# Forget-gate rows in four column groups of TensorE, folded by a 0/1 product, and moved behind the first query tiles

## Chip, cores and metric

The kernel runs on one core of a Trainium2 chip. The metric is the device time of one execution in microseconds (us), the median of several runs. All data is 32-bit floating point.

## What is computed

The program is two blocks behind each other. The first is a pre-norm transformer with two layers over 272 tokens (16 meta tokens and 256 real ones) and width 1024; the second is a longer block with two gated recurrences over the same 256 tokens. The change lies in the first block, in both layers. What matters of its reference:

```python
def mixer_sublayer(h, pre_g, ..., w_in, b_forget, ...):
    u = rms_norm(h, pre_g)
    z = jnp.einsum("bld,de->ble", u, w_in)
    q, k, v, f_logit, a_val, a_gate, sc_b, sc_c, sc_x = jnp.split(z, idx, axis=-1)
    log_f = jax.nn.log_sigmoid((f_logit + b_forget).astype(jnp.float32))
    ...
    y_attn = forgetting_attention(q.reshape(hs), k.reshape(hs), v.reshape(hs), log_f)
    # logit[t,s] = q_t.k_s / sqrt(Dh) + F[t] - F[s],  F = inclusive cumsum of log f
```

`q`, `k` and `v` have 512 columns each, `f_logit` has 8 (one for each head). All come from the same product of the normed input `u` with the matrix `w_in`.

## The kernel before

The kernel is written with one instruction stream for each engine and semaphores between them. Activations stand transposed: a feature of 128 lies on the 128 partitions, and the 272 tokens (`T1`) are the columns. So `u` is the tile `U`, eight blocks of 128x272. Weights come through four slots `W[0]` to `W[3]`, which SyncE (SP) loads in a fixed order with `load(r, ...)`: each load waits for `done[r]`, which TensorE raises when it has last used the slot, and raises `land[r]` when it has landed. Sums of TensorE stand in eight PSUM banks; a bank is taken with `take(b)`, which waits for `free[b]`, and whoever has read it raises `free[b]`.

The order of work in the attention part of a layer, with line numbers of the profile:

- `first_group` (L929 to L949) multiplies the value and gate columns of the convolution branch, in slots 1 and 2, with the input before it is scaled by the norm. VectorE's `scaled` (L2567) then makes `U` block by block (L2573, semaphore `us`), four blocks, two bank evictions (L2579), four blocks, two evictions.
- In layer 0 TensorE turns some rows of the second block's context (`context_tiles`, L746 and L759) at this place.
- `forget_rows` (L793 to L800, called at L982) multiplies slot 3, which holds the 8 forget columns (SP, L616), with `U`: eight steps whose stationary operand has 8 columns, into `bank[4][0:8]`. It is the first work on `U`, so each of its steps waits for its block of `U`.
- `slot_fm` (L775, matmuls at L786) for slots 0, 1, 2, 3: the eight query and key tiles. Slot r writes banks 2(r%2) and 2(r%2)+1.
- Then the first value rows (L1002, L996), the scores of the last 16 queries (L1075), the scores of the heads (L1018, L1019), and the rest of the attention with the two other branches between.

ScalarE (ACT, L1913 to L1933) follows: a sigmoid for the convolution branch (L1915), the forget rows with their bias out of the bank (L1917, into `FX`), a table load, then Abs, Exp and Ln (L1922, L1924, L1926, into `FT`, semaphore `f_act`), and only then the evictions of the query and key tiles (`heads`, L1930 and L1931). VectorE runs the 31 taps of the causal convolution (L2770, L2772); before tap 10 it waits for `f_act` and makes the cumulative sum of the forget logs (L2760 to L2764, semaphore `f_ready`). GpSimd (POOL) then sends that sum by two DMAs into the key tiles (L1750, L1751), where the scores use it. VectorE reads the first scores (L2779) behind the last tap.

`SEL` is a 128x8 tile of zeros and ones that VectorE makes once near the start (L2525): row p has its one in column c where p is c, 32+c, 64+c or 96+c. It already serves another part of the kernel.

Of the kernel before, what the change touches and what calls it, by code (L numbers as in the profile page):

```python
# [10 lines left out]
ACT = mybir.ActivationFunctionType  # L11
AX_X = mybir.AxisListType.X

P = 128
D = 1024
KD = D // P
META = 16
SEQ = 256
T1 = META + SEQ
LAYERS = 2  # L20
HEADS = 8
DH = 64
# [235 lines left out]
def first_and_second_block(nc, a, out):  # L258
# [4 lines left out]
    with ctx:  # L263
        def sb(name, shape, dt=F32):
            return ctx.enter_context(nc.sbuf_tensor(name, shape, dt))

        S = Semaphores(lambda name: ctx.enter_context(nc.semaphore(name)))
        bank = [ctx.enter_context(nc.psum_tensor(f"bank{b}", [P, 512], F32)) for b in range(8)]

        W = [sb(f"W{r}", [P, SK, SW]) for r in range(SLOTS)]
# [5 lines left out]
        SEL = sb("SEL", [P, 8])  # L277
# [67 lines left out]
        QA = cut(HEADS, T1)  # L345
# [15 lines left out]
        FT = cut(T1)  # L361
# [167 lines left out]
        w_in = a["w_in"].rearrange("l (k p) n -> l p k n", p=P)  # L529
# [5 lines left out]
        COL = dict(q=0, k=512, v=1024, f=1536, val=A0, gate=A0 + 256, sc_b=A0 + 512, sc_c=A0 + 768, sc_x=A0 + 1024)  # L535
# [23 lines left out]
        def _(eng):  # L559
            p = Count(eng, places)  # L560
# [7 lines left out]
            def context_rows():  # L568

                for dst, src in ((XC[:, 0, :], ctxt[0:P, :]), (XC[:, 1, :], ctxt[P:2 * P, :]),  # L570
                                 (CR[0:KD, :], a["c_2"].rearrange("a (t p) -> (a t) p", p=P)),
                                 (CR[KD:2 * KD, :], a["c_ctx_2"].rearrange("(t p) -> t p", p=P))):
                    eng.dma_start(dst, src).then_inc(S.ctx_in, p.inc(S.ctx_in, 16))

            def load(r, src, dst=None):

                eng.wait_ge(S.done[r], p.next(S.done[r]))
                k, n = src.shape[1], src.shape[2]
                eng.dma_start(W[r][:, 0:k, 0:n] if dst is None else dst, src).then_inc(S.land[r], p.inc(S.land[r], 16))

            def strip(w, c, k0=0, k=KD, n=SW):
                return w[:, k0:k0 + k, bass.ds(c, n)] if not isinstance(c, int) else w[:, k0:k0 + k, c:c + n]
# [22 lines left out]
            for l in range(LAYERS):  # L605
                if l == 0:
                    p.skip(S.done[0])

                def cols(t, c, n=SW, k0=0, k=KD):
                    return t[bass.ds(l, 1), :, k0:k0 + k, c:c + n].rearrange("a p k n -> (a p) k n")  # L610

                load(1, cols(w_in, COL["val"]))
                if l == 0:
                    eng.wait_ge(S.x_in, p.now(S.x_in))
                load(2, cols(w_in, COL["gate"]))
                load(3, cols(w_in, COL["f"], HEADS))  # L616
                if l == 0:
                    context_rows()
                load(0, cols(w_in, COL["q"]))
                load(1, cols(w_in, COL["q"] + SW))  # L620
                load(2, cols(w_in, COL["k"]))
                load(3, cols(w_in, COL["k"] + SW))
                load(0, cols(w_in, COL["v"]))
                load(1, cols(w_in, COL["sc_c"]))
                load(2, cols(w_in, COL["sc_x"]))
                load(3, cols(w_in, COL["v"] + SW))
                load(0, cols(w_in, COL["sc_b"]))
                eng.dma_start(W[0][:, KD:KD + 2, :], cols(pw, 0, k=2)).then_inc(S.land[0], p.inc(S.land[0], 16))

                for n in range(4):  # L630
                    load((2 + n) % 4, strip(w_ada, (l * 4 + n) * SW))
                p.skip(S.done[1])
                for c, r in enumerate((2, 3, 0, 1)):
                    load(r, cols(w_out, c * SW))

                def up(r, c):

                    for rr, base in ((r, 0), (r + 1, FF)):
                        load(rr, w_up[bass.ds(l, 1), :, :, bass.ds(base + c, SW)].rearrange("a p k n -> (a p) k n"))

                for i in range(5):
                    up(2, i * (2 * SW))
                    if i == 0:
                        parameters2() if l else load_parameters(eng, p, 1)
                    up(0, i * (2 * SW) + SW)
                up(2, 10 * SW)
                for i in range(2):
                    for j in range(2):
                        for half in range(2):
                            load(2 * j + half, w_down[bass.ds(l, 1), :, half * SK:(half + 1) * SK,  # L650
                                                      bass.ds(i * (2 * SW) + j * SW, SW)]
                                 .rearrange("a p k n -> (a p) k n"))
# [67 lines left out]
        def _(eng):  # L720
            p = Count(eng, places)
# [6 lines left out]
            mm = eng.matmul  # L728

            def take(b):  # L730
                eng.wait_ge(S.free[b], p.next(S.free[b]))
# [58 lines left out]
            def u1(kk):  # L790
                return U[:, kk, 0:T1]

            def forget_rows():  # L793

                eng.wait_ge(S.land[3], p.next(S.land[3], 16))
                take(4)
                for kk in range(KD):
                    eng.wait_ge(S.us, p.now(S.us) - (KD - 1 - kk))
                    last = mm(bank[4][0:HEADS, 0:T1], W[3][:, kk, 0:HEADS], u1(kk), start=kk == 0, stop=kk == KD - 1)
                last.then_inc(S.done[3], p.inc(S.done[3]))  # L800

            def seven_products(chain, kt, w, slots, left, right, sums, ready=(1, 0, 0), tokens=(0, 0, 0, 0), halves=None, swap=False):

# [167 lines left out]
            for l in range(LAYERS):  # L971
# [7 lines left out]
                    context_tiles()  # L979
                p.leave(f"mixed{l}")  # L980
                p.skip(S.us, KD)
                forget_rows()  # L982
                for r in (0, 1, 2, 3):
                    slot_fm(r, u1, T1)

                def values(r, i):
# [85 lines left out]
                for odd in range(2):  # L1072
                    for pair in range(HEADS // 2):
                        rows, j = slice(32 * pair, 32 * pair + 32), 2 * pair + odd
                        last = mm(bank[6][rows, 0:T1], QC[:, j, rows], KA[:, j, :], start=odd == 0, stop=odd == 1, skip_group_check=True)  # L1075
# [12 lines left out]
                for g in range(0, P, 32):  # L1088
                    last = mm(bank[6][g:g + 32, 2 * P:3 * P], SPX[:, 2 * P:2 * P + 32], ident[:, :], start=True, stop=True,
                              skip_group_check=True)  # L1090
# [24 lines left out]
                for t in range(2):  # L1115
                    take(2 + t)
                    for kk in range(2):
                        last = mm(bank[2 + t][:, 0:T1], W[0][:, KD + kk, t * P:(t + 1) * P], CS[:, kk, :], start=kk == 0, stop=kk == 1)
# [23 lines left out]
                for r, t in tiles:  # L1142
                    for k in HK[6:]:
                        last = out_step(r, t, k)
# [147 lines left out]
            for c in range(2):  # L1292
                cc = slice(c * SEQ, (c + 1) * SEQ)
                for k in range(KD):
                    eng.wait_ge(S.u, p.next(S.u))
                    last = mm(bank[5][0:104, cc], W[3][:, k, 0:104], U[:, k, cc], start=k == 0, stop=k == KD - 1, skip_group_check=True)
# [333 lines left out]
            for k in (6, 7):  # L1630
                eng.wait_ge(S.hsq, p.next(S.hsq))
                last = mm(bank[4][:, 0:SEQ], mean_d[:, :], SQ[:, k, 0:SEQ], start=False, stop=k == 7)
# [191 lines left out]
        def _(eng):  # L1824
            p = Count(eng, places)
            for b in range(8):
                p.skip(S.free[b])
            act = eng.activation
# [21 lines left out]
            def tile(r, t, fn, tiles=2, sem=S.order_act):  # L1850

                b = 2 * (r % 2) + t
                if t == tiles - 1:
                    eng.wait_ge(S.done[r], p.next(S.done[r]))
                else:
                    eng.wait_ge(S.half[r], p.next(S.half[r]))
                fn(bank[b]).then_inc(sem, p.inc(sem))
                eng.wait_ge(sem, p.now(sem))
                eng.sem_inc(S.free[b], 1)
# [35 lines left out]
            for l in range(LAYERS):  # L1895
# [5 lines left out]
                if l == 0:  # L1901
                    p.skip(S.tr_full, 6)
                    for n, (t, half) in enumerate((t, half) for t in range(2) for half in range(2)):
                        b, c = 5 + n % 3, SEQ + t * P
# [9 lines left out]
                eng.wait_ge(S.ag, p.next(S.ag))  # L1914
                act(AG[:, :, :], AG[:, :, :], ACT.Sigmoid).then_inc(S.gate, p.inc(S.gate))  # L1915
                eng.wait_ge(S.done[3], p.next(S.done[3]))
                act(FX[0:HEADS, :], bank[4][0:HEADS, 0:T1], ACT.Identity, bias=PLs[l][0:HEADS, C_BF:C_BF + 1]).then_inc(S.order_act, p.inc(S.order_act))  # L1917
                eng.wait_ge(S.order_act, p.now(S.order_act))
                eng.sem_inc(S.free[4], 1)
# [6 lines left out]
                act(FT[0:HEADS, :], FT[0:HEADS, :], ACT.Ln, bias=1.0).then_inc(S.f_act, p.inc(S.f_act))  # L1926
                eng.wait_ge(S.f_act, p.now(S.f_act))

                def heads(dst, m, b, scale):
                    act(dst[0:DH, 2 * m, :], b[0:DH, 0:T1], ACT.Copy, scale=scale)  # L1930
                    return act(dst[DH:P, 2 * m + 1, :], b[DH:P, 0:T1], ACT.Copy, scale=scale)  # L1931

                for m in range(4):  # L1933
                    tile(m // 2, m % 2, lambda b: heads(QA, m, b, -DH ** -0.5), sem=S.qk_in if m == 3 else S.order_act)
                for m in range(4):
                    tile(2 + m // 2, m % 2, lambda b: heads(KA, m, b, 1.0), sem=S.qk_in if m == 3 else S.order_act)
# [105 lines left out]
                for n, r in enumerate((2, 3, 0, 1)):  # L2042
                    for t in range(2):
                        m = 2 * n + t
# [54 lines left out]
                for n in range(4):  # L2099
                    j = 2 * (n % 2)  # L2100
                    snapshots(n % 2, T1 // 2, SNL[:, n % 2], (j, j + 1))
                    for t in range(2):
                        m = 2 * n + t
# [195 lines left out]
            for i in range(PAIRS):  # L2299
# [9 lines left out]
                for h in range(2):  # L2309
                    r = slice(DH * h, DH * h + DH)  # L2310
# [1173 lines left out]
```

## Time and profile before

| what | value |
|---|---|
| median of 3 runs | 1980.59 us (1980.49 to 1982.06) |
| the profiled execution, its own time | 1983.45 us |
| span of its records | 1981.7 us |
| TensorE (PE) busy | 1953.0 us, 99% |
| VectorE (DVE) busy | 1244.5 us, 63% |
| ScalarE (ACT) busy | 570.0 us, 29% |
| GpSimd (POOL) busy | 218.1 us, 11% |
| granted TensorE clock, mean | 0.997 |

The rows come from one profiled execution. "Busy" is the time in which an engine had an instruction; the records of TensorE overlap, since matmuls are pipelined, so that the distance from one record to the next, and not the duration of one, is what a matmul costs in a stream. The chain of waits is the way back from the last instruction of the kernel to the first, at each step to what released it; a piece of it names an engine, a line and its number of instructions, and its length is time that the kernel really spent.

### The profile page before, as it was taken

How to read it: one execution, taken by the hardware profiler on the slowest of the kernel's cores; microseconds unless marked ns; L12 is line 12 of the kernel's file. 1: busy time of each engine (PE TensorE's matmuls, PEld its weight loads, DVE VectorE, ACT ScalarE, POOL GpSimd, SP SyncE). 2: the span in 40 equal slices, each digit the busy share in tenths (PEclk: the TensorE clock that was granted, in tenths of full speed). 3: DMA queues.
4: the chain of work that ended last, by engine and by line, in shares of the span. 5: the costliest groups of instructions: out<-in, count | busy, mean ns of one | idle time of the engine just before them, and what ended most of it. 6: DMA issues, size and time to landing. Idle time of an engine off the chain costs nothing.

```text
span 1981.7 us, 31216 instructions
## 1 busy us (share of the span) xinstructions
PE 1953.0 (99%) x12471; PEld 1760.4 (89%) x12471; DVE 1244.5 (63%) x2521; ACT 570.0 (29%) x1371; POOL 218.1 (11%) x267
## 2 busy tenths in 40 slices
PE   8999999999999999999999999999999999999998
PEld 7878999977799998888888888888888889999998
DVE  5525987572378866899769455343456666766664
ACT  3343332224533313111110013322343323132212
POOL 5110340312014200000000001001212100000000
PEclk9999999999999999999999999999999999999999
DMA  6354554443545542555545446332222224545552
GB/s 195 96 180 140 169 176 150 123 150 106 179 149 167 185 139 80 183 167 164 167 150 162 132 118 189 102 103 89 86 64 64 78 72 149 169 132 169 171 176 81
DMA packets 274874, 273.61 MB, mean 138 GB/s; under 512 B 11022, under 2 KB 272378, under 8 KB 274730
## 3 DMA queue, kind: packets, MB, share of 16 engines
q1 hardware_dynamic: 272920, 267.65, 42.3%
q0 software_dynamic: 1216, 3.32, 0.6%
q8 instruction: 99, 1.62, 0.4%
q10 hardware_dynamic: 594, 0.65, 0.1%
q14 instruction: 45, 0.37, 0.1%
HBM read 270.38 MB, written 1.08 MB: 137 GB/s over the span
## 4 chain that ended last, share of the span: by engine, by line
PE 93%; DVE 3%; ACT 1%; DMA 1%; issue 1%; POOL 0%; DVEq 0%; SPq 0%; ACTq 0%; POOLq 0%
PE bank L808 51%; PE bank L1282 8%; PE bank L786 8%; PE bank L1463 5%; PE bank L937 3%; PE bank L1512 3%; PE bank L1563 2%; PE bank L1002 1%; PE bank L1447 1%; PE bank L1052 1%; PE bank L1525 1%; PE bank L1011 1%; PE bank L1199 1%; PE bank L1193 1%; PE bank L773 0%
## 5 line engine op out<-in xcount | busy, mean ns | idle before, releaser
L808 PE MATMUL bank<-arena,SQ 128*128 128x136 f32 (+2 forms) x2176 | 341.4, 308 | 0.4 <-ACT arena L1878 0.4
L808 PEld LDWEIGHTS bank<-arena,SQ 128*128 128x128 f32 x2176 | 307.0, 191 | 17.6 <-ACT arena L1878 0.6
L808 PE MATMUL bank<-arena,W 128*128 128x136 f32 (+2 forms) x1824 | 272.6, 301 | 2.7 <-issue 2.1
L808 PEld LDWEIGHTS bank<-arena,W 128*128 128x128 f32 x1824 | 247.6, 191 | 15.3 <-issue 4.1
L1878 ACT ACTIVATE H<-bank 128x128 f32<-128x128 f32 (+1 forms) x260 | 82.3, 317 | 536.8 <-PE bank L808 536.8
L808 PE MATMUL bank<-U,W 128*128 128x136 f32 (+2 forms) x1296 | 194.6, 303 | 0.0
L808 PEld LDWEIGHTS bank<-U,W 128*128 128x128 f32 x1296 | 176.4, 191 | 10.9 <-issue 2.9
L786 PE MATMUL bank<-U,W 128*128 128x272 f32 (+1 forms) x576 | 133.1, 392 | 1.2 <-ACT U L2157 0.7
L2979 DVE SCALAR_TENSOR_TENSOR W<-W,CC 128x256 f32<-128x256 f32 x280 | 128.3, 483 | 7.0
L786 PEld LDWEIGHTS bank<-U,W 128*128 128x128 f32 x576 | 109.0, 190 | 24.4 <-issue 2.3
L808 PE MATMUL bank<-arena 128*128 128x136 f32 (+1 forms) x1024 | 124.1, 278 | 0.0
L808 PEld LDWEIGHTS bank<-arena 128*128 128x128 f32 x1024 | 120.6, 191 | 0.0
L1282 PE MATMUL bank<-W,U 128*128 128x256 f32 (+1 forms) x512 | 100.5, 355 | 0.0
L808 PE MATMUL bank<-U,SQ 128*128 128x136 f32 (+2 forms) x608 | 98.2, 304 | 0.0
L1878 ACT ACTIVATE arena<-bank 128x136 f32<-128x136 f32 x176 | 49.2, 280 | 169.0 <-PE bank L808 168.7
L1282 PEld LDWEIGHTS bank<-W,U 128*128 128x128 f32 x512 | 86.8, 190 | 11.5 <-issue 2.0
L808 PEld LDWEIGHTS bank<-U,SQ 128*128 128x128 f32 x608 | 85.9, 191 | 4.1
L1775 POOL TENSOR_TENSOR SQ<-W 128x512 f32<-128x512 f32 x32 | 40.8, 1274 | 268.0 <-PE bank L808 268.0
L1819 POOL TENSOR_TENSOR W<-W 128x512 f32<-128x512 f32 x32 | 41.7, 1304 | 255.4 <-PE bank L1463 173.0
L2878 DVE SCALAR_TENSOR_TENSOR arena<-arena,PL 128x270 f32<-128x270 f32 x72 | 61.8, 859 | 2.6
L1795 POOL DMA_DIRECT2D gate_rows<-arena x4 | 2.1, 540 | 541.6 <-ACT arena L2260 541.6
L937 PE MATMUL bank<-arena,W 128*128 128x272 f32 x256 | 60.3, 394 | 1.4 <-ACT arena L1868 1.4
(446 smaller groups left out, 3123.3 us busy)
## 6 DMA issues: line engine op xcount, KB each, us to landing
W<-in_ffn_w_up_dram SPq DMA_DIRECT2D x44, 1024.0 KB, 5.1
W<-in_ffn_w_in_dram SPq DMA_DIRECT2D x44, 1024.0 KB, 5.1
W<-in_ada_w_dram SPq DMA_DIRECT2D x36, 1024.0 KB, 7.2
W<-in_mix_w_in_dram SPq DMA_DIRECT2D x36, 1024.0 KB, 5.4
W<-in_w_in_dram SPq DMA_DIRECT2D x22, 1024.0 KB, 5.3
W<-in_ffn_w_down_dram SPq DMA_DIRECT2D x16, 1408.0 KB, 6.4
W<-in_ffn_w_out_dram SPq DMA_DIRECT2D x16, 1408.0 KB, 6.2
W<-in_w_out_dram SPq DMA_DIRECT2D x8, 1024.0 KB, 8.2
```

Source lines behind the costliest of these rows:

```text
L786: last = mm(bank[b][0:m, 0:n], W[r][:, kk, t * P:t * P + m], rhs(kk), start=kk == 0, stop=kk == k - 1)
L808: last = mm(o, a(k), b[:, k], start=not adds and k == 0, stop=k == kt - 1, skip_group_check=True)
L937: return mm(bank[2 * (r % 2) + t][:, c0:c0 + n], W[r][:, k, t * P:(t + 1) * P], rhs(k), start=k == 0, stop=k == KD - 1, skip_group_check=True)
L1282: last = mm(o, x, y, start=i == 0, stop=i == n - 1 and bias is None, skip_group_check=True)
L1463: ins = mm(o, x, y, start=clear and k == 0, stop=k == 3, skip_group_check=True)
L1512: last = mm(bank[b][:, c:c + SW], tok(k), W[r][:, k, :], start=k == 0, stop=k == KD - 1, skip_group_check=True)
L1563: last = mm(o, x, y, start=True, stop=True, skip_group_check=True)
L1775: eng.tensor_tensor(WS[n % 2][:, 0], part(1, 0), part(1, 1), ALU.add).then_inc(S.order_pool, p.inc(S.order_pool))
L1819: eng.tensor_tensor(WSR[o], x, y, op).then_inc(S.wsum, p.inc(S.wsum))
L1878: act(sn[:, i, :], bank[b][:, c:c + w], ACT.Copy).then_inc(S.snap, p.inc(S.snap))
L2878: stt(CZ[:, i, 2:], Z[:, g % 2, i, 0:T1 - 2], w(0), CZ[:, i, 2:], ALU.mult, ALU.add).then_inc(sem, p.inc(sem))
L2979: ins = stt(o, x, c, o, ALU.mult, ALU.add) if k else ts(o, x, c, None, ALU.mult)
```

## The change

The forget columns are computed at another place and in another shape.

- The load of slot 3 takes 32 columns from the first forget column on, and not 8. The 24 others belong to the next matrix and are not used.
- The first query tile comes first on TensorE, and its steps now wait for the blocks of `U`.
- The forget columns follow. Step kk writes partitions 32(kk%4) to 32(kk%4)+31 of bank 4, so that steps 0 to 3 begin four sums in four column groups and steps 4 to 7 end them. `done[3]` is raised behind them.
- ScalarE copies the whole bank (128x272) into `FT`, frees bank 4, and evicts the first query tile.
- TensorE does the second query tile, then one product with `SEL` as the stationary operand and `FT` as the moving one: it adds the four partial sums into `bank[4][0:8]`.
- ScalarE then goes on as before with bias, table load, Abs, Exp and Ln, and evicts the second query tile and the others behind that.

```diff
-                load(3, cols(w_in, COL["f"], HEADS))
+                load(3, cols(w_in, COL["f"], 32))
...
-            def forget_rows():
+            def first_query_tile():
+
+                eng.wait_ge(S.land[0], p.next(S.land[0], 16))
+                take(0)
+                for kk in range(KD):
+                    eng.wait_ge(S.us, p.now(S.us) - (KD - 1 - kk))
+                    last = mm(bank[0][:, 0:T1], W[0][:, kk, 0:P], u1(kk), start=kk == 0, stop=kk == KD - 1)
+                last.then_inc(S.half[0], p.inc(S.half[0]))
+
+            def second_query_tile():
+
+                take(1)
+                for kk in range(KD):
+                    last = mm(bank[1][:, 0:T1], W[0][:, kk, P:2 * P], u1(kk), start=kk == 0, stop=kk == KD - 1)
+                last.then_inc(S.done[0], p.inc(S.done[0]))
+
+            def forget_parts():
 
                 eng.wait_ge(S.land[3], p.next(S.land[3], 16))
                 take(4)
                 for kk in range(KD):
-                    eng.wait_ge(S.us, p.now(S.us) - (KD - 1 - kk))
-                    last = mm(bank[4][0:HEADS, 0:T1], W[3][:, kk, 0:HEADS], u1(kk), start=kk == 0, stop=kk == KD - 1)
+                    g = 32 * (kk % 4)
+                    last = mm(bank[4][g:g + 32, 0:T1], W[3][:, kk, 0:32], u1(kk), start=kk < 4, stop=kk >= 4, skip_group_check=True)
                 last.then_inc(S.done[3], p.inc(S.done[3]))
+
+            def forget_fold():
+
+                take(4)
+                mm(bank[4][0:HEADS, 0:T1], SEL[:, :], FT, start=True, stop=True).then_inc(S.gf_full, p.inc(S.gf_full))
...
-                forget_rows()
-                for r in (0, 1, 2, 3):
+                first_query_tile()
+                forget_parts()
+                second_query_tile()
+                forget_fold()
+                for r in (1, 2, 3):
                     slot_fm(r, u1, T1)
...
                 eng.wait_ge(S.done[3], p.next(S.done[3]))
+                act(FT, bank[4][:, 0:T1], ACT.Copy).then_inc(S.order_act, p.inc(S.order_act))
+                eng.wait_ge(S.order_act, p.now(S.order_act))
+                eng.sem_inc(S.free[4], 1)
+
+                def heads(dst, m, b, scale):
+                    act(dst[0:DH, 2 * m, :], b[0:DH, 0:T1], ACT.Copy, scale=scale)
+                    return act(dst[DH:P, 2 * m + 1, :], b[DH:P, 0:T1], ACT.Copy, scale=scale)
+
+                tile(0, 0, lambda b: heads(QA, 0, b, -DH ** -0.5))
+                eng.wait_ge(S.gf_full, p.next(S.gf_full))
                 act(FX[0:HEADS, :], bank[4][0:HEADS, 0:T1], ACT.Identity, bias=PLs[l][0:HEADS, C_BF:C_BF + 1]).then_inc(S.order_act, p.inc(S.order_act))
...
-                for m in range(4):
+                for m in range(1, 4):
                     tile(m // 2, m % 2, lambda b: heads(QA, m, b, -DH ** -0.5), sem=S.qk_in if m == 3 else S.order_act)
```

## Rows read from the trace of the kernel before

**Rows 1.** The page: engines, and the chain of waits by engine.

```profile
PE 1953.0 (99%) x12471; PEld 1760.4 (89%) x12471; DVE 1244.5 (63%) x2521; ACT 570.0 (29%) x1371; POOL 218.1 (11%) x267
...
PE 93%; DVE 3%; ACT 1%; DMA 1%; issue 1%; POOL 0%; DVEq 0%; SPq 0%; ACTq 0%; POOLq 0%
```

**Rows 2.** Chain of waits, layer 0: start, length (us), engine, line, records.

```profile
33.97 3.76 PE bank L799 x16
37.73 29.53 PE bank L786 x128
67.26 3.45 PE bank L1002 x16
70.72 1.05 PE bank L1075 x16
71.77 0.42 PE bank L1018 x2
```

**Rows 3.** Chain of waits, layer 1, the same place.

```profile
408.54 0.45 DVE U L2573
...
409.04 2.00 PE bank L799 x8
411.04 29.53 PE bank L786 x128
```

**Rows 4.** Chain of waits, layer 0, further on.

```profile
78.56 1.00 PE bank L996 x16
79.57 0.37 PE bank L1087 x2
...
84.48 0.22 PE bank L1018 x2
...
89.79 7.33 PE bank L786 x32
...
117.52 2.03 PE bank L1118 x8
```

**Rows 5.** Timeline, ACT and DVE, layer 0: start, length, engine, line, [idle before].

```profile
37.77 0.48 ACT L1917 ACTIVATE arena<-bank,PL 8x272 f32<-8x272 f32 x1 [0.35 <-PE bank L799]
38.35 1.28 ACT L1834 ACT_TABLE_LOAD   x1
...
40.57 0.43 ACT L1926 ACTIVATE arena<-arena 8x272 f32<-8x272 f32 x1
41.70 0.39 ACT L1930 ACTIVATE arena<-bank 64x272 f32<-64x272 f32 x1 [0.70 <-PE bank L786]
...
47.75 0.29 DVE L2760 TENSOR_SCALAR arena<-arena 8x272 f32<-8x272 f32 x1
...
49.28 19.99 DVE L2772 SCALAR_TENSOR_TENSOR arena<-arena,PL 128x272 f32<-128x272 f32 x42
```

**Rows 6.** Timeline, ACT and DVE, layer 1.

```profile
411.73 0.46 ACT L1917 ACTIVATE arena<-bank,PL 8x272 f32<-8x272 f32 x1
...
414.50 0.43 ACT L1926 ACTIVATE arena<-arena 8x272 f32<-8x272 f32 x1
...
422.14 0.29 DVE L2760 TENSOR_SCALAR arena<-arena 8x272 f32<-8x272 f32 x1
...
423.68 19.94 DVE L2772 SCALAR_TENSOR_TENSOR arena<-arena,PL 128x272 f32<-128x272 f32 x42
```

**Rows 7.** Windows of 1 or 2 us: busy by engine, PEclk, DMA share, GB/s.

```profile
20.00:21.00 1.00, 1.00 (x6) 0.84 (x5) 0.00 (x0) 0.00 (x0) 0.80 (x3) 1.00 0.00 0
...
392.00:394.00 2.00, 2.00 (x10) 1.66 (x9) 2.00 (x7) 1.87 (x7) 0.00 (x0) 1.00 0.00 0
```

**Rows 8.** Chain of waits behind the attention, layer 0, then layer 1.

```profile
125.92 0.59 ACT arena L1885
...
493.85 1.91 PE bank L894 x32
495.75 0.02 issue
495.77 8.53 DMA W<-in_w_out_dram
```

**Rows 9.** Chain of waits: products that begin behind a wait or another shape.

```profile
387.28 0.70 PE bank L916 x2
387.97 0.47 PE bank L918 x2
```

More of the change, by code:

```diff
@@ L1927, in _ @@
                 eng.wait_ge(S.f_act, p.now(S.f_act))
-                def heads(dst, m, b, scale):
-                    act(dst[0:DH, 2 * m, :], b[0:DH, 0:T1], ACT.Copy, scale=scale)
-                    return act(dst[DH:P, 2 * m + 1, :], b[DH:P, 0:T1], ACT.Copy, scale=scale)
-                for m in range(4):
+                for m in range(1, 4):
                     tile(m // 2, m % 2, lambda b: heads(QA, m, b, -DH ** -0.5), sem=S.qk_in if m == 3 else S.order_act)
```

## The prediction

> **What bounds the kernel now.** I read the page first. TensorE is busy 99% of the span, and the chain of waits runs 93% through it [rows 1]. So a matmul that is taken away counts, unless something else was waiting close behind. The question is then local: is TensorE the limit at the forget rows, and until the next place where it waits for somebody? The chain of waits answers that in both layers. In layer 0 the 16 records of the forget rows (L799) stand in the chain with 3.76 us, and the 128 records of the eight query and key tiles follow at once with 29.53 us, then the value rows and the last queries' scores [rows 2]. In layer 1 the chain comes out of VectorE, which makes block 4 of `U` at 408.54; only the last four steps of L799 are in it, 2.00 us, and the same 29.53 us follow [rows 3]. From there it is TensorE without a gap up to 125.7 in layer 0 and 495.8 in layer 1; the pieces that stand there then, an eviction by ScalarE in one layer and a weight load in the other, are both started by TensorE's own last product [rows 8], so they move with it.
>
> **Prices.** A steady 128-column step on 272 tokens: 32 records took 7.33 us, 0.229 us each [rows 4]; a tile of 16 is 3.66 us. The forget rows took 3.76 us for 16 records though they have only 8 columns: the time goes by moving columns, and 0.10 is what their entry costs [rows 2]. Behind them the 128 records of L786 took 29.53 us, where 128 x 0.229 is 29.31: leaving the narrow shape costs about 0.20. So the forget rows cost 3.76 + 0.20 = 3.96 us a layer.
>
> For the four column groups the trace has a row of the very shape: L1075, 16 records of 32 columns on 272 tokens, eight steps that go round four groups, took 1.05 us, entry included [rows 2]. L996, the same on 256 tokens, took 1.00 [rows 4]. Leaving: the two records of L1018 behind L1075 took 0.42, against 0.22 at the steady place [rows 2, 4], so 0.20; behind L996 it is 0.37 against 0.22, 0.15 [rows 4]; L1118, 8 records behind a 64-column shape, took 2.03 against 1.83, 0.20 again [rows 4]. I take 1.05 + 0.20 = 1.25 us.
>
> The fold is two records on 272 tokens with 8 stationary columns: 2 x 0.229 = 0.46, entry 0.10 as at L799, leaving 0.20: 0.76 us. It isn't in the trace as such. From below it is bounded by 0.46 + 0.15 = 0.61, were its entry free; from above by L916, two records that began cold behind a wait and took 0.70 where L918 beside it took 0.47 [rows 9], and with entry and leaving 1.00.
>
> A word on the skill. The rows show that a change of shape costs 0.10 going in and 0.15 to 0.20 coming out [rows 2, 4]. The Trainium skill, page "TensorEngine Tiling (Array Packing)", section "Key Properties", says that changing the tiling mode drains TensorE, and that different tiles run in parallel. The rows agree with both. The first speaks against this change, which has two narrow stretches where there was one; it is in the sum at the rows' price, so the sum is the same with or without the page.
>
> **The sum.** Layer 0, from 33.97 to the end of the key tiles. Before: 3.76 + 29.53 = 33.29 us [rows 2]. After: the first query tile 3.66, with 0.10 for its beginning as L799 had it; the groups 1.25; the second query tile 3.66; the fold 0.76; six tiles left, 96 x 0.229 = 21.98. Together 31.41, so 1.88 us less.
>
> Layer 1, from 409.04, where block 4 of `U` is there. Before: 2.00 + 29.53 = 31.53 [rows 3]. After: four steps of the first query tile, 2.00 as now and up to 0.10 more, because the weight load of 128 columns that stands bare behind the wait is longer; then 1.25, 3.66, 0.76 and 21.98. That is 29.65 to 29.75, so 1.78 to 1.88 less; I take 1.83. The sum is 3.7 us. The profiled span of 1981.7 becomes 1978.0, its own time of 1983.45 becomes 1979.7, and the median of 1980.59 becomes 1976.9. With the bounds above (fold 0.61 or 1.00, leaving 0.15 or 0.20 at two places, groups 1.00 or 1.05) each layer saves 1.5 to 2.2, and the kernel 3.1 to 4.3.
>
> **What I cost at nothing, and what hides it.**
> - The query load. Slot 0 is now needed one product earlier, at 33.97 and at 406.7. DMA traffic had ended by 20 us and by 392 us [rows 7], 14 us before.
> - The wider load of slot 3, 128 KB for 32 KB. Behind it on SP's queue stand the context rows and the query load, which have the same 14 us. The refill of slot 3 waits for `done[3]`, 1.2 us later than now; that key strip is used six tiles, 22 us, later.
> - ScalarE's added copy, 128x272 out of PSUM, about the 0.48 of L1917 [rows 5]. It starts at about 39.0 in layer 0, when the groups end; the fold asks for it at 42.6, and the second query tile lies between. Behind the copy stand the eviction of the first query tile, ready in time, and bank 0 isn't needed before the first key tile.
> - The new wait of ScalarE for the fold. Queued behind it: bias, table load, Abs, Exp, Ln, and all evictions from the second query tile on. In layer 0 the fold ends at 33.97 + 3.76 + 1.25 + 3.66 + 0.56 = 43.2; L1917 starts 5.5 us later than its 37.77, and Ln ends at 41.0 + 5.5 = 46.5. VectorE asks for it at 47.75 [rows 5]: 1.2 us are left. In layer 1 the fold ends at 409.04 + 2.00 + 1.25 + 3.66 + 0.56 = 416.5, 4.8 us later than 411.7; Ln ends at 419.7, VectorE asks at 422.1 [rows 6]: 2.4 us are left. Bank 1, evicted behind Ln, is needed only by the second key tile, over 5 us on.
> - What is late next. VectorE ends its taps at 49.28 + 19.99 = 69.3 in layer 0, and 423.68 + 19.94 = 443.6 in layer 1 [rows 5, 6]; that doesn't move. It reads the scores of L1075, which end at 71.8 [rows 2] and would end at 69.9; in layer 1 they end at 445.1 and would end at 443.2. So in layer 1 VectorE comes 0.4 us late. TensorE has 3.5 us of value rows before it asks for anything that hangs on this, so it costs nothing; it would once the gain of a layer passed some 3 us.
>
> **Rivals.**
> 1. More than the sum, a gain above 4.3. It needs the switches to be cheaper in the new place, for instance entry and leaving hidden by the queue of weight loads, 0.3 us at four places. All rows of narrow shapes show them bare. It would give 1975.7.
> 2. The gain is partly given back. The two waits behind the attention (5.8 us by ScalarE, 8.53 by a DMA [rows 8]) are started by TensorE, but the DMA of layer 1 shares its queues with the loads ahead of it. If those are the real limit, layer 1 keeps nothing: 1980.6 - 1.9 = 1978.7. Against it: those loads are released by TensorE too.
> 3. The groups don't overlap, since they write one bank and stream the same `U`. Then 16 records cost 3.76 + 0.20 as now, and the fold comes on top: 2 x 0.76, 1982.1. Against it stands L1075, with one bank too. It decides as soon as the groups take over 3.0 us.
> 4. Slower outright: ScalarE's chain comes late for VectorE. It decides when Ln ends over 1.2 us later than worked out in layer 0 (2.4 in layer 1): VectorE's taps stand, then the scores' minima, then TensorE at the second statistics product. To cost more than the gain it must be late by about 1.2 + 0.6 + 3 us in layer 0; an eviction queue as late as 7 us would give 1980.6 - 3.7 + 2 x 4 = 1984.9. Nothing on ScalarE is that long: its longest item here is the table load of 1.28.
>
> **How the numbers follow.** The forecast, 3.1 to 4.3 us saved, has 0.72; rival 1 has 0.07, rival 2 0.13, rival 3 0.03, rival 4 0.05. A measurement of this kernel can tell about 0.2%, 4.0 us, from no change, and the forecast lies just under that line: of its 0.72 some 0.28 lie above it. Faster by over 0.2% is then 0.28 + 0.07 = 0.35; slower is rival 4 with 0.05; within is the rest, 0.60. The median itself spread by 1.6 us over three runs, which I add: the range goes from 1975.4 (the upper bound of the gain, and some spread) to 1979.7 (rival 2, and some spread).
>
> **What would show it.** In the chain of layer 0, the first query tile 3.76, the groups near 1.05 at about 37.7, the second query tile 3.86 with the leaving cost in it, the fold near 0.56 at about 42.6, and the value rows beginning at 65.4 for 67.26. VectorE's L2760 must stay at 47.75 and 422.1; an idle time named L1926 before it speaks for rival 4. L2779 must wait 0.7 us for L1075 in layer 0 and not at all in layer 1. The groups at over 3 us would be rival 3. A gain at the value rows that is gone behind the weight load of 495.8 would be rival 2. The prediction is wrong if the fold costs over 1 us, or if the difference at the value rows doesn't reach the end.

## The result, and the profile after

The changed kernel took 1986.19 us (median of 18 runs, 1982.97 to 1989.38), the kernel before 1981.88 us (18 runs, 1980.3 to 1983.91). The ratio is 1.0022, with a 95% interval of 1.0014 to 1.0029: slower by 4.3 us, where 3.7 us faster were forecast. The median lies 6.5 us above the upper end of the range. The profiled execution of the changed kernel took 1984.51 us, its span is 1982.8.

The chain of waits of the changed kernel, layer 0 first (start and length in us, engine, line, records). Lines have moved: L799 is now the first query tile, L815 the four groups, L806 the second query tile, L821 the fold, L786 the six other tiles, L1026 the value rows.

```profile
32.09 0.23 PE bank L759
32.32 0.74 issue
33.06 3.91 PE bank L799 x16
36.97 1.05 PE bank L815 x16
38.02 3.86 PE bank L806 x16
41.88 0.56 PE bank L821 x2
42.44 22.20 PE bank L786 x96
64.64 3.45 PE bank L1026 x16
```

From the end of L759 to the value rows it is 32.32 us, for 33.29 before [rows 2]. So layer 0 did gain, 0.97 us. What was computed for each product is there to a few hundredths: groups 1.05, second tile 3.86, fold 0.56. But 0.74 us of "issue", idle time with no releaser that the profile could name, stand ahead of L799.

The same stretch in layer 1:

```profile
401.41 2.75 PE bank L958 x12
404.16 3.77 issue
407.93 6.93 PE bank L799 x16
414.86 1.05 PE bank L815 x16
415.92 3.86 PE bank L806 x16
419.78 0.56 PE bank L821 x2
420.33 22.20 PE bank L786 x96
442.53 3.45 PE bank L1026 x16
```

Here are the two losses: 3.77 us idle, and 6.93 us for a tile that takes 3.9. From the statistics (the two records that average the squares for the norm, which end at 401.41) to the value rows it is 41.12 us, for 36.53 before. Before, the chain at this place ran through VectorE, and the forget rows were at work meanwhile [rows 3]. Windows of 1 us in the changed kernel say why the tile is slow (busy of PE, PEld, DVE, ACT, POOL, then PEclk, the granted clock, then DMA share and GB/s):

```profile
406.00:407.00 1.00, 0.00 (x0) 0.00 (x0) 1.00 (x4) 0.00 (x0) 0.00 (x0) 1.00 1.10 378
407.00:408.00 1.00, 0.07 (x1) 0.10 (x1) 0.85 (x4) 0.00 (x0) 0.00 (x0) 0.62 1.09 347
408.00:409.00 1.00, 1.00 (x3) 0.77 (x4) 0.36 (x1) 0.46 (x1) 0.00 (x0) 0.50 1.10 352
...
413.00:414.00 1.00, 1.00 (x4) 0.72 (x3) 0.96 (x3) 0.00 (x0) 0.00 (x0) 0.50 0.00 0
414.00:415.00 1.00, 1.00 (x8) 0.55 (x10) 0.96 (x3) 0.00 (x0) 0.00 (x0) 0.97 0.00 0
```

TensorE stood idle, the granted clock went from 1.00 to 0.50 (2.4 to 1.2 GHz) late in that idle time, and it stayed there for nearly all of the tile. And VectorE at that time (timeline; L2609 are its evictions of the convolution branch):

```profile
405.92 1.50 DVE L2603 TENSOR_TENSOR U<-arena,RS 128x272 f32<-128x272 f32 x4
407.33 1.02 DVE L2609 TENSOR_TENSOR arena<-bank,RS 128x272 f32<-128x272 f32 x2
```

The first of the two evictions of 407.33 reads bank 0 and frees it; L799 starts at 407.93. The first query tile is summed in bank 0. The gate columns, which `first_group` put in slot 2, stand in banks 0 and 1, and `scaled` frees these last of all, behind the eight blocks of `U`. Before the change the forget rows, in bank 4, lay between, and nobody saw that wait. That the idle time is this wait is so far a reading of the code and of two times that lie close together; the experiments test it.

### The profile page after: what moved, and what is told of

Its sections match the earlier page's. It is cut to its first block, busy times and chain, and to the rows that moved or that the text cites. A ratio compares the mean times of both kernels' runs of the same rounds, so it can differ in the third digit from the quotient of the medians.

```text
span 1982.8 us, 31228 instructions
## 1 busy us (share of the span) xinstructions
PE 1948.9 (98%) x12475; PEld 1757.2 (89%) x12475; DVE 1245.1 (63%) x2521; ACT 570.9 (29%) x1373; POOL 217.7 (11%) x267
## 4 chain that ended last, share of the span: by engine, by line
PE 90%; DVE 5%; DMA 1%; ACT 1%; issue 1%; POOL 0%; SPq 0%; DVEq 0%; ACTq 0%; POOLq 0%
PE bank L829 50%; PE bank L1306 8%; PE bank L786 7%; PE bank L1487 5%; PE bank L958 3%; PE bank L1536 2%; PE bank L1587 1%; PE bank L1026 1%; PE bank L1471 1%; PE bank L1076 1%; PE bank L1549 1%; PE bank L1035 1%; PE bank L1217 1%; PE bank L1223 1%; DVE arena L2908 1%
## 5 line engine op out<-in xcount | busy, mean ns | idle before, releaser
L829 PEld LDWEIGHTS bank<-U,W 128*128 128x128 f32 x1296 | 176.4, 191 | 10.9 <-issue 2.9
L786 PE MATMUL bank<-U,W 128*128 128x272 f32 (+1 forms) x512 | 118.4, 392 | 1.2 <-ACT U L2187 0.7
L786 PEld LDWEIGHTS bank<-U,W 128*128 128x128 f32 x512 | 96.8, 190 | 21.9 <-issue 2.3
```

The lines of the kernel that those rows point to most:

```text
L786: last = mm(bank[b][0:m, 0:n], W[r][:, kk, t * P:t * P + m], rhs(kk), start=kk == 0, stop=kk == k - 1)
L829: last = mm(o, a(k), b[:, k], start=not adds and k == 0, stop=k == kt - 1, skip_group_check=True)
```

## The experiments

**Theory A.** The first query tile waits for bank 0; the granted clock falls in the idle time and costs as much again. **Theory B.** It waits for the query strip's landing, or for TensorE's own instructions. **Theory C.** The groups, the fold, ScalarE's wait or the new order cost more than their rows. All ratios below are against the kernel before, with the changed kernel at 4.3 us slower.

**The first query tile in bank 7.**

```diff
-                take(0)
+                take(7)
...
-                    last = mm(bank[0][:, 0:T1], W[0][:, kk, 0:P], ...)
+                    last = mm(bank[7][:, 0:T1], W[0][:, kk, 0:P], ...)
...
-                tile(0, 0, lambda b: heads(QA, 0, b, -DH ** -0.5))
+                eng.wait_ge(S.half[0], p.next(S.half[0]))
+                heads(QA, 0, bank[7], -DH ** -0.5).then_inc(S.order_act, p.inc(S.order_act))
+                eng.wait_ge(S.order_act, p.now(S.order_act))
+                eng.sem_inc(S.free[7], 1)
```

> The changed kernel, with the first query tile summed in bank 7, which nobody holds at that time, and evicted by ScalarE from there; all else as changed. Theory A (the first query tile waits for bank 0, which VectorE frees only after all blocks of U and the eviction of the first gate tile, 4.5 us idle in the two layers, and the granted clock falls in layer 1 behind the longer idle time): the 0.74 and 3.77 us ahead of L799 are gone but for the wait for block 4 of U, its 16 records in layer 1 take 3.7 to 4.0 us at clock 1.0 where they took 6.93, and the kernel is 3.3 to 4.0 us faster than before. Theory B (the wait is for the landing of the query strip, or for instructions of TensorE): the idle time stays, 3.8 us in layer 1, and the kernel is some 4 us slower than before. Theory C (the groups or the fold cost more than their rows): faster than before by under 2 us.

Measured: 1979.14 us (11 runs), ratio 0.9982 (0.9973 to 0.9990), 3.1 us faster than before and 7.1 faster than the changed kernel. A bank's number alone does it, though the gain is a little under the 3.3 to 4.0 us expected. Its chain in layer 1:

```profile
406.75 0.45 DVE U L2606
407.20 0.04 issue
407.25 2.10 PE bank L799 x8
409.35 1.05 PE bank L815 x16
410.40 3.87 PE bank L806 x16
414.26 0.56 PE bank L821 x2
414.82 22.20 PE bank L786 x96
437.02 3.45 PE bank L1026 x16
```

That is the prediction's sum, piece by piece: the last four steps behind block 4 of `U` at 2.10 (2.00 to 2.10 forecast), and the rest at its price. Theory B falls, since the same instructions use the same query strip here, and earlier: the first half of the tile (timeline) begins 2.6 us behind the statistics of layer 1, which end at 402.24, where the changed kernel's began 6.5 us behind them.

```profile
404.82 2.00 PE L799 MATMUL bank<-U,W 128*128 128x272 f32 x8
```

Of theory C nothing is left but 0.6 us of the 3.7, and 0.53 us of that stand ahead of L799 in layer 0; the run with bank 4 below tests whether that is ScalarE freeing bank 7 late.

**The idle time of layer 1 filled.** 16 products of two constants, in a bank that nobody reads, ahead of the first query tile.

```diff
+                if l:
+                    take(7)
+                    keep_busy(bank[7][:, 0:P], 16)
+                    eng.sem_inc(S.free[7], 1)
                 first_query_tile()
```

> The changed kernel, with 16 products of 128x128 constants (32 records, about 3.5 us, into bank 7, not used) ahead of the first query tile in layer 1. They fill the idle time and add no work behind it. Theory A with the clock as the second half of the loss: the first query tile still starts at about the same place behind VectorE's eviction, but at clock 1.0, with 3.9 us for 6.93; the time falls by about 3 us against the changed kernel, to before plus 0.5 to 1.5 us, and the spread of the runs (6.4 us for the changed kernel, 3.6 for before) falls to about that of before. Without the clock's part: no change against the changed kernel, before plus 4 us, spread as there.

Measured: 1986.77 us (11 runs), ratio 1.0016 (1.0007 to 1.0025). By the median that is a miss: no gain. The 11 runs lie in two groups, five from 1982.27 to 1982.97 and six from 1986.77 to 1987.72. The profiled execution (1987.72 us) is of the upper one, and its chain shows that the step in question came out as expected, and what happened elsewhere. First layer 0, then layer 1:

```profile
35.35 5.59 PE bank L799 x16
...
408.12 3.57 PE bank L773 x32
411.69 0.20 issue
411.89 3.91 PE bank L799 x16
```

With the idle time filled, the tile of layer 1 took 3.91 us. But in layer 0 TensorE had stood idle for 1.66 us in this execution, not 0.74, and the clock fell behind that idle time, some way into the tile (it averages 0.84 from 36 to 37 us and is 0.50 after it): 5.59 us for 3.91. So the next kernel fills both.

**The idle time of both layers filled.**

```diff
+                take(4)
+                keep_busy(bank[4][:, 0:P], 16 if l else 8)
+                eng.sem_inc(S.free[4], 1)
                 first_query_tile()
```

> The changed kernel with constant products (not used) ahead of the first query tile in both layers, 8 in layer 0 (1.8 us) and 16 in layer 1 (3.5 us). With the filling in layer 1 alone the runs fell into two groups, 1982.3 to 1983.0 and 1986.8 to 1987.7 us, and the profile of the second group had the low clock in layer 0 behind an idle time of 1.66 us. If that low clock makes the second group, it is gone here: all runs between before plus 0.5 and before plus 3 us, median before plus 1.6 (the wait itself in layer 1, and up to 1.0 us by which the 8 products outlast the wait in layer 0). If the second group has another cause, half of the runs stay 4 us above the others.

Measured: 1983.54 us (11 runs, 1982.53 to 1987.09), ratio 1.0009 (1.0000 to 1.0018), 1.5 us slower than before, where 1.6 were expected. Nine of the 11 runs lie below 1984.5 and two above 1986, so the upper group is nearly gone. The changed kernel with its idle time filled by useless work is 2.7 us faster than with none: that part of the loss is the clock. The chains of layer 1 give the same division, from the statistics to the value rows: 34.78 us with bank 7, where neither wait nor low clock stands, 38.10 here and 41.12 in the changed kernel, so 3.3 us for the wait and 3.0 for the clock. The two runs above 1986 us, which the expectation excluded, stay unexplained.

**The new order alone.** The old forget rows with 8 columns, the first query tile ahead of them, in bank 0. The waits for the blocks of `U` go over to the query tile (the two new functions are those of the changed kernel, and are not printed).

```diff
-                    eng.wait_ge(S.us, p.now(S.us) - (KD - 1 - kk))
...
-                forget_rows()
-                for r in (0, 1, 2, 3):
+                first_query_tile()
+                forget_rows()
+                second_query_tile()
+                for r in (1, 2, 3):
                     slot_fm(r, u1, T1)
```

> The kernel before, with only the order changed: first query tile (bank 0, waiting for the blocks of U), then the forget rows with 8 columns as before, then the second query tile and the rest. No groups, no fold, ScalarE as before. Theory A: the same waits of about 0.7 and 3.8 us and the same low clock in layer 1 as in the changed kernel, and the forget rows at 3.96 us a layer for 2.01: before plus 4.3 plus 3.9, so about 8 us slower than before. If the loss came from the groups, the fold or ScalarE's added wait, this kernel would be equal to before within 1 us.

Measured: 1987.07 us (6 runs), ratio 1.0027 (1.0016 to 1.0039), 5 us slower than before; 8 were expected. Its chain in layer 1 (L814 are the forget rows):

```profile
406.13 3.77 issue
409.91 5.59 PE bank L799 x16
415.50 3.76 PE bank L814 x16
```

The same 3.77 us of idle time with neither groups nor fold in the kernel: it comes with the order. The sum missed by about 3 us. I had taken the clock's price as fixed, and here the tile took 5.59 for 6.93, which is 1.3 us of it. The rest isn't shown; it comes from six runs of a kernel whose runs spread by 5.4 us.

**The new order alone, with bank 7.** As the last, with the first query tile in bank 7.

> The kernel before with the new order alone (first query tile, forget rows with 8 columns, second query tile), the first query tile in bank 7. Theory A: without the wait for bank 0 the order costs nearly nothing: 0.5 us in layer 0, where ScalarE's context evictions free bank 7 late, and 0.1 to 0.2 us a layer for the longer bare weight loads; before plus 0.5 to 1.0 us. The difference to the run with groups and bank 7 (3.1 us faster than before) is then what groups and fold are worth, 3.6 to 4.1 us. A theory by which the place of the forget rows matters in itself has this kernel slower than before by 2 us or more.

Measured: 1983.03 us (11 runs), ratio 1.0004 (0.9995 to 1.0013), 1.0 us above before, which the interval doesn't tell from no change. The order costs nearly nothing once the bank is free. Against the kernel with groups and bank 7 it is 3.9 us: that is what groups and fold are worth, and the prediction's prices gave 2 x 1.95.

**The groups at the old place.** The four groups wait for the blocks of `U`, the first query tile follows in bank 0.

```diff
                 take(0)
                 for kk in range(KD):
-                    eng.wait_ge(S.us, p.now(S.us) - (KD - 1 - kk))
...
                 take(4)
                 for kk in range(KD):
+                    eng.wait_ge(S.us, p.now(S.us) - (KD - 1 - kk))
...
+                forget_parts()
                 first_query_tile()
-                forget_parts()
```

> The changed kernel, with the four groups at the old place ahead of the first query tile: they wait for the blocks of U into bank 4, and the first query tile stays in bank 0. The forget rows of before were 3.8 us long and covered VectorE's eviction of bank 0; the groups are 1.05 us. Theory A: layer 0 gains about 1.4 us; in layer 1 the groups end with block 7 of U at 410.4 (places of before) and bank 0 is free at 410.5, so the tiles end 0.2 us later than before: in sum 1.0 to 1.5 us faster than before, if the gaps of under 2 us each leave the clock at 1.0. If it falls there too, up to 3 us more, so 1 to 2 us slower than before.

Measured: 1980.49 us (11 runs), ratio 0.9991 (0.9982 to 1.0000), 1.7 us faster. About half of the gain is left by the medians, though the interval reaches to no change: the groups are shorter than the forget rows were, so TensorE stands in gaps between the blocks of `U` where it used to work. In layer 1 the chain from the statistics to the value rows took 36.98 us for 36.53 before, nothing gained; in layer 0, between the same places, 36.98 for 38.16, so 1.2 us gained. No low clock stands at either place in its profile.

**The wait alone.** The kernel before, with one line more.

```diff
             def forget_rows():
 
+                eng.wait_ge(S.free[0], p.now(S.free[0]) + 1)
                 eng.wait_ge(S.land[3], p.next(S.land[3], 16))
```

> The kernel before, with one wait added and nothing else: TensorE waits for bank 0 to be free ahead of the forget rows, and not behind them. Theory A, the wait alone makes the loss: layer 1 begins the forget rows at 410.5 instead of 406.7 (places of before) and ends its tiles 3.2 us later at full clock, layer 0 0.8 to 1.7 us later, so before plus 4.0 us in the best runs; with the low clock behind the idle time up to 5 us more, median before plus 6 to 8. A theory by which the loss lies in the new products or in the new order has this kernel at before plus 1 us or less, since VectorE frees the bank at 410.5, before the forget rows of before ended.

Measured: 1988.58 us (5 runs, 1985.91 to 1991.89), ratio 1.0034 (1.0021 to 1.0047), 6.6 us slower, and 3.9 in the best run, both as expected. Neither order nor products are changed here. Its chain in layer 1 names what the changed kernel's called "issue":

```profile
409.32 1.50 DVE U L2574 x4
410.82 0.36 DVE arena L2580
411.18 0.03 issue
411.21 0.03 DVEq L2582
411.24 0.04 issue
411.28 5.52 PE bank L800 x16
```

The chain goes through the last four blocks of `U`, then through VectorE's eviction of bank 0, to TensorE. From the end of the statistics to the value rows it is 41.5 us for 36.5.

**The changed kernel twice more**, one execution each.

> The changed kernel once more, to see how far the price of the same idle time varies between executions. If the low clock behind the idle time of layer 1 varies in length, the 16 records of L799 there take anything between 3.9 and 7 us, and a fall in layer 0, where the idle time is 0.7 or 1.7 us, comes only with the longer of the two. If it is fixed, they take 6.9 us again.

> As for the look before: the changed kernel again, the length of L799's 16 records in both layers is what is read.

Measured: 1988.51 and 1987.46 us. The first one's chain in layer 0:

```profile
35.63 1.99 issue
37.63 3.91 PE bank L799 x16
```

The second one's, layer 0 and layer 1:

```profile
33.89 1.66 issue
35.55 5.59 PE bank L799 x16
...
408.34 3.78 issue
412.12 5.59 PE bank L799 x16
```

The idle time of layer 1 is the same to 0.01 us in all three executions, and the tile behind it took 6.93, 6.69 and 5.59 us. The idle time of layer 0 was 0.74, 1.99 and 1.66, and the tile behind it took 3.91, 3.91 and 5.59: the longest idle time had no low clock behind it. So the wait is fixed in layer 1 and varies in layer 0, and the clock's price varies in both. That fits the spread of 6.4 us over the changed kernel's 18 runs, of which one has a profile.

**Bank 4 for the first query tile, bank 7 for groups and fold.**

```diff
-                take(0)
+                take(4)
...
             def forget_parts():
-                take(4)
+                take(7)
...
             def forget_fold():
-                take(4)
+                take(7)
```

(Products and ScalarE's reads name the banks in the same way.)

> The changed kernel with the first query tile in bank 4 and the groups and the fold in bank 7: in layer 0 bank 4 is free at once, and bank 7 by the time the groups want it. Against the run with the query tile in bank 7 the 0.53 us ahead of L799 in layer 0 go: 3.5 to 3.7 us faster than before, faster than both kernels. If that gap has another cause, the result is as for bank 7, 3.1 us faster.

Measured: 1978.41 us (11 runs), ratio 0.9984 (0.9975 to 0.9992), 3.6 us faster than before and the fastest of all by the median. Its chain in layer 0:

```profile
35.44 0.23 PE bank L759
35.67 3.86 PE bank L799 x16
39.54 1.05 PE bank L815 x16
```

The gap ahead of L799 is gone. From there to the value rows it is 31.54 us for 33.29 before, and in layer 1, from the statistics, 34.77 for 36.53: 1.75 and 1.76 us gained, where the sum said 1.88 and 1.83. The run is 0.7 us below the one with bank 7 by the medians, and 0.5 when each is taken against its own runs of before. That agrees with the 0.53 but is within the intervals; it is the chain that shows it.

## Why the prediction was wrong

**What bounds the kernel: right, and read too narrowly.** The chain did run through TensorE at this place. But I took from it that whatever TensorE did first could start when the forget rows had.

**The prices: right.** Groups 1.05, leaving 0.20, second tile 3.86, fold 0.56 and 0.20 behind it: the chain of the changed kernel shows each. The fold is the one operation that wasn't in the trace, and the row of nearest shape, L799 with its 8 columns, gave its time.

**The step that failed** is the first item of "What I cost at nothing": "The query load. Slot 0 is now needed one product earlier". I asked whether the weights had landed, which they had, and not whether the bank was free. A product has three things to wait for: its stationary operand, its moving operand, and the bank. The item on the copy even names bank 0, but only for its next user. The front part says that slot r writes banks 2(r%2) and the next, and that VectorE's two last evictions are behind all of `U`. Slots 0 and 2 share banks 0 and 1; slot 2 held the gate columns. The trace of before had the times too, in rows that the prediction doesn't use, VectorE's timeline in layer 0 and layer 1:

```profile
35.03 1.01 DVE L2579 TENSOR_TENSOR arena<-bank,RS 128x272 f32<-128x272 f32 x2
...
409.96 1.02 DVE L2579 TENSOR_TENSOR arena<-bank,RS 128x272 f32<-128x272 f32 x2
```

Two evictions in 1.02 us, so bank 0 is free near 410.5. With that the sum of layer 1 reads: 410.5 + 3.86 for the whole tile, in place of 2.00 to 2.10 from 409.04. That is 3.2 us more, for 1.83 forecast as gain. In layer 0 the bank is free near 35.5, 1.5 us behind the 33.97 at which the tile was to begin, for 1.88 forecast as gain (0.74 us in the changed kernel's first profile, 1.66 and 1.99 in the others). Both together make an estimate of about 1 us slower in place of 3.7 faster, before a word on the clock; the kernel with its idle time filled measured 1.5 us slower.

**The step moved past a queue.** The forget rows were not only work. They had been placed where the one bank pair was still held, and they wrote another bank. I did ask of each of ScalarE's and VectorE's waits what was queued behind it, but not of the wait that the moved tile brought along itself.

**The clock: not in the prediction at all.** The profile of before had granted clocks below 1 only near the start (0.83 from 10 to 20 us), near 1180 us (0.66 over 10 us) and at the end. The new idle time on TensorE had a second price, which no row near it showed in advance. Here filling the idle time was worth 2.7 us of the changed kernel's median.

**The rivals.** Rival 4, slower because VectorE waits for ScalarE's chain, had the sign, and its wait did come, but it cost nothing. In layer 0 of the profiled execution Ln ended 0.4 us ahead of VectorE's question (1.2 forecast; the 0.74 of idle time took most of the difference). In layer 1 VectorE waited (timeline; L1960 is Ln, L2790 the first step of the cumulative sum, L2809 the first scores):

```profile
423.70 0.29 DVE L2790 TENSOR_SCALAR arena<-arena 8x272 f32<-8x272 f32 x1 [4.22 <-ACT arena L1960]
...
447.11 0.44 DVE L2809 CUSTOM_DVE_ANT_0 arena<-bank,maskC 128x272 f32<-128x272 f32 x1 [1.95 <-PE bank L1099]
```

That is a consequence of the late and slow query tile, and not the loss itself: behind its taps VectorE still waited 1.95 us for TensorE's scores, and TensorE is busy without a gap from there to 494 us. In the two other executions VectorE waited 4.0 and 2.9 us there, and 1.0 and 2.3 in layer 0, with TensorE as busy. With bank 7 or 4 it doesn't wait for Ln in either layer. Rivals 1, 2 and 3 didn't occur: the gain of 3.1 and 3.6 us with another bank reached the end of the kernel, behind the weight load of layer 1 too. The forecast of 0.05 for slower was too small, because the list of waits was taken as complete.

## What to carry to other kernels

When a product is moved ahead, list all that it waits for at the new place, and the output bank is on that list: find its last reader there, and that reader's end in the trace. An idle time named "issue" ahead of a matmul can be a bank wait; a chain in which the same wait is added alone names the engine. A new idle time on TensorE cost itself here and, where the granted clock fell in it or behind it, up to about as much again (1.7 us for 1.66, 1.7 to 3.0 for 3.77), and that second part varied from run to run: a change that widens the spread of the runs is to be searched for one.

## What the hardware showed beyond that

- The granted clock fell from 1.00 to 0.50 in or behind the idle time of 3.77 us in all four executions that had it unfilled, and behind 1.66 us in both that had it, but not behind the 0.74 us of the changed kernel's first profile, nor behind the 1.99 us of the next. So the length of the idle time alone doesn't say here whether the clock falls. In the first profile it fell 0.7 us before TensorE went on, in the run with layer 1 filled about 1.3 us after. With the same idle time of 3.77 us in layer 1, 16 records of 272 columns took 6.93, 6.69, 5.59 and, in the kernel with the order alone, 5.59 us, where they take 3.9 at full clock.
- The beginning of the kernel varies in the same way. The 20 constant records of L773 ahead of the first products took 4.06 us in the profile before, and 2.43, 4.56 and 4.06 in three executions of the changed kernel. The 1.63 us between the first two are part of why the two profiled spans lie only 1.1 us apart while the medians lie 4.3 apart: they come and go between executions of one kernel, so they say nothing of the change.
- VectorE's second four blocks of `U` in layer 0 took 1.50 us in five of the profiles and 2.42 to 2.75 in the seven others. The long ones are those in which GpSimd's selects on `QA` (L1744 of the kernel before) began less than 1.0 us behind the first block, or ahead of it; from 1.05 us on they are short. GpSimd's selects begin at 33.3 to 33.7 us in all profiles, VectorE's blocks follow the L773 above. So a slow start also lengthened the wait for bank 0, 1.66 and 1.99 us for 0.74. That the selects cause it is argued from times that coincide; no run took them away.
